# Attention batches reordered: low-rank heads, then sink heads, then top-k heads

**Trace summary.** How to read it: one execution, slowest core, us unless ns; L and a number is a source line. 1 busy time by engine, 2 the same in 40 slices (tenths; PEclk the granted TensorE clock), 3 DMA queues, 4 the chain that set the end, 5 groups by cost and what they waited for, 6 DMA issues and landing times.

```text
span 3697.1 us, 42010 instructions
## 1 busy us (share of the span) xinstructions
PE 3342.4 (90%) x14542; PEld 2627.9 (71%) x14542; DVE 1970.5 (53%) x3088; ACT 1412.5 (38%) x2064; POOL 290.9 (8%) x203
## 2 busy tenths in 40 slices
PE   8797898887978989799988899989998999979998
PEld 6566776765666767588866688867886767658886
DVE  5754676468546764554455544455344343455343
ACT  4453566444535664322222222232223444432221
POOL 0001122300011223000010000010001000010000
PEclk9778999997799999899989899989998989989998
DMA  3101588421014985132312132323233212013232
GB/s 118 43 1 58 179 299 302 153 69 43 1 57 159 313 300 173 54 99 88 105 52 72 63 104 89 100 71 123 92 103 108 86 35 69 23 46 95 93 98 78
DMA packets 174972, 389.47 MB, mean 105 GB/s; under 512 B 11313, under 2 KB 70065, under 8 KB 174193
## 3 DMA queue, kind: packets, MB, share of 16 engines
q1 hardware_dynamic: 173424, 377.45, 31.2%
q0 software_dynamic: 1408, 10.23, 0.8%
HBM read 381.34 MB, written 6.29 MB: 105 GB/s over the span
## 4 chain that ended last, share of the span: by engine, by line
PE 71%; DVE 13%; DMA 6%; ACT 4%; DVEq 3%; issue 2%; POOL 0%; SPq 0%; ACTq 0%; POOLq 0%
PE ps L519 19%; PE ps L521 18%; PE ps L520 18%; DMA gate_up_stage<-in_w_gu 6%; PE ps L596 4%; DVE moe_lo L1618 4%; PE ps L618 3%; PE ps L602 2%; ACT moe_hi L956 2%; PE ps L698 2%; PE ps L767 1%; PE ps L569 1%; PE ps L661 1%; PE ps L586 1%; DVE tmp L1820 1%
## 5 line engine op out<-in xcount | busy, mean ns | idle before, releaser
L1308 DVE TENSOR_TENSOR w_lo<-w_stage,w_hi 128x1024 fp32r<-128x1024 f32 (+3 forms) x360 | 461.6, 1282 | 928.0 <-ACT w_hi L956 925.1
L519 PE MATMUL ps<-xs_hi,w_hi 128*128 128x512 f32 (+2 forms) x2032 | 825.1, 406 | 116.0 <-DVE xs_lo L1808 75.7
L521 PE MATMUL ps<-xs_hi,w_lo 128*128 128x512 f32 (+2 forms) x2032 | 814.1, 401 | 0.0
L520 PE MATMUL ps<-xs_lo,w_hi 128*128 128x512 f32 (+2 forms) x2032 | 812.9, 400 | 0.0
L956 ACT ACTIVATE w_hi<-w_stage 128x1024 fp32r<-128x1024 f32 (+3 forms) x360 | 393.2, 1092 | 1062.4 <-PE ps L521 1050.5
L519 PEld LDWEIGHTS ps<-xs_hi,w_hi 128*128 128x128 f32 (+2 forms) x2032 | 389.0, 191 | 240.8 <-issue 86.3
L521 PEld LDWEIGHTS ps<-xs_hi,w_lo 128*128 128x128 f32 (+2 forms) x2032 | 390.0, 192 | 91.0
L520 PEld LDWEIGHTS ps<-xs_lo,w_hi 128*128 128x128 f32 (+2 forms) x2032 | 390.9, 192 | 85.3
L1618 DVE TENSOR_TENSOR moe_lo<-gate_up_stage,moe_hi 128x1024 fp32r<-128x1024 f32 x224 | 281.5, 1296 | 132.1 <-ACT moe_hi L956 131.7
L519 PE MATMUL ps<-h_hi,w_hi 128*128 128x512 f32 x704 | 276.6, 393 | 0.0
L521 PE MATMUL ps<-h_hi,w_lo 128*128 128x512 f32 x704 | 276.3, 392 | 0.0
(11 more groups left out here) (324 smaller groups left out, 4752.5 us busy)
## 6 DMA issues: line engine op xcount, KB each, us to landing
gate_up_stage<-in_w_gu SPq DMA_DIRECT2D x112, 1024.0 KB, 5.8
w_stage<-in_f_gu SPq DMA_DIRECT2D x174, 512.0 KB, 3.5
down_stage<-in_w_dn SPq DMA_DIRECT2D x112, 512.0 KB, 5.2
w_stage<-in_f_dn SPq DMA_DIRECT2D x64, 704.0 KB, 4.0
w_stage<-in_w_in SPq DMA_DIRECT2D x30, 512.0 KB, 3.5
w_stage<-in_d_qk SPq DMA_DIRECT2D x24, 512.0 KB, 3.5
w_stage<-in_w_out SPq DMA_DIRECT2D x16, 512.0 KB, 3.5
w_stage<-in_d_v SPq DMA_DIRECT2D x12, 512.0 KB, 3.5
```

Of the source, the lines that this page charges most:

```text
L519: pe.matmul(o, lh, rh, start=start, stop=False)
L520: pe.matmul(o, lh, rl_, start=False, stop=False)
L521: return pe.matmul(o, ll, rh, start=False, stop=stop)
L1308: tt(w_lo[:, s, 0:n], stage[:, s, 0:n], w_hi[:, s, 0:n].bitcast(F32), ALU.subtract).then_inc(w_split, 1)
```

**Starting point.**

- median of 3 runs: 3694.38 us (3687.59 to 5898.83)
- the profiled execution: time: 3698.91 us
- the profiled execution: span: 3697.1 us
- mean granted TensorE clock: 0.917
- busy: PE, PEld, DVE, ACT, POOL: 90%, 71%, 53%, 38%, 8%
- chain that ended last: PE, DVE, DMA, ACT: 71%, 13%, 6%, 4%

**Computes.**

```python
for l in range(DEPTH):                     # DEPTH = 2
    h = jnp.einsum('bsd,dc->bsc', x, w_in[l])
    a_q, a_k, a_v, b_q, b_k, b_v, i_q, i_k, i_w, c_q, c_kv, c_kr = split_cols(h)
    o_a = sliding_window_sink_attn(...)    # 8 heads, window 128, one sink logit for each head
    o_b = indexer_sparse_attn(...)         # 4 heads, each query keeps its top 128 keys by an index score
    q_c = jnp.einsum('bsr,rc->bsc', rms_norm(c_q, c_q_norm_g[l]), w_uq[l])
    kv_c = jnp.einsum('bsr,rc->bsc', rms_norm(c_kv, c_kv_norm_g[l]), w_ukv[l])
    o_c = mla_attn(...)                    # 4 low-rank heads, causal, 96 features for q and k, 64 for v
    mix = jnp.concatenate([o_a, o_b, o_c], axis=-1)
    x = layer_norm(DEEPNORM_ALPHA * x + jnp.einsum('bsm,md->bsd', mix, w_out[l]), ln1_g[l], ln1_b[l])
    x = layer_norm(DEEPNORM_ALPHA * x + moe_ffn(...), ln2_g[l], ln2_b[l])
```

**Change tried.** The generator of the batches yields the low-rank heads first, then the sink heads, then the top-k heads. Each batch of sink heads carries its own number, nth, which takes the place of the batch's number in the two waits that count those batches. The rounds stay with the first 25 iterations.

```diff
         def batches():
             for qt in range(NT):
+                yield dict(sinks=False, tiles=slice(6, 8), at=qt * P, units=[
+                    dict(q=qc[0:96, h, qt * P:qt * P + P], keys=[(kc[0:96, h, 0:qt * P + P], 0)],
+                         W=(qt + 1) * P, mask=mask_c[:, (3 - qt) * P:T], scale=96 ** -0.5, sink=None, col=h, o=64 * h,
+                         v=[vc[:, b, 64 * h:64 * h + 64] for b in range(qt + 1)]) for h in range(4)])
+            for qt in range(NT):
                 k0 = max(qt - 1, 0)
-                yield dict(sinks=True, tiles=slice(0, 4), at=qt * P, units=[
+                yield dict(sinks=True, nth=qt, tiles=slice(0, 4), at=qt * P, units=[
...
-            for qt in range(NT):
-                yield dict(sinks=False, tiles=slice(6, 8), at=qt * P, units=[
-                    dict(q=qc[0:96, h, qt * P:qt * P + P], keys=[(kc[0:96, h, 0:qt * P + P], 0)],
-                         W=(qt + 1) * P, mask=mask_c[:, (3 - qt) * P:T], scale=96 ** -0.5, sink=None, col=h, o=64 * h,
-                         v=[vc[:, b, 64 * h:64 * h + 64] for b in range(qt + 1)]) for h in range(4)])
             for qt in range(NT):
                 yield dict(sinks=False, tiles=slice(4, 6), at=qt * P, units=[
...
-                        act.wait_ge(sink_in, l * NT + B + 1)
+                        act.wait_ge(sink_in, l * NT + BA[B]["nth"] + 1)
...
-                        v.wait_ge(sink_done, l * NT + B + 1)
+                        v.wait_ge(sink_done, l * NT + ba["nth"] + 1)
```

**Effect.** Change in run time: +1.8%.

The changed kernel took 3763.53 us (median of 4 runs, 3754.73 to 3768.12) against 3701.53 us before. The ratio is 1.0182, 95% interval 1.0152 to 1.0211: slower by 1.8%. One of the four executions of the kernel before was in a slow state (5898.83 us) and is left out of the ratio, which is therefore not the quotient of the two medians. The profiled execution's span is 3763.6 us, 66.5 us more than before.

A forecast was written before the change was run, and what follows sets the result against it. Attention was taken as bound by TensorE at its granted clock, with VectorE's rounds weighing on the low-rank heads; 12 to 18 plus about 4 us a layer, less an early rise, gave about 32 us: 3726 us, range 3682 to 3758.

The forecast's parts named there:

- the stage would be longer: Attention stage, both layers: longer by 16 to 22 us a layer, less what an early clock rise saves, about 32 us in all.
- the forecast's 16 to 22 us a layer: Attention stage: the low-rank heads' 12 to 18 us and the top-k heads' about 4 us, sink heads no gain.
- the ramp that the low-rank heads paid: Start of the top-k heads, after the sink heads: they begin at the lower clock and pay about 4 us.
- the sink heads would lose the clock and run at 2.62 us a unit: Sink heads, now after the low-rank heads: the clock falls again in the first eight; the rest run at 2.62 us as before.
- The reason given: First eight sink heads: one block wide with a round each, they leave TensorE so idle that the clock falls.
- No gain: Sink heads behind the low-rank heads: at 2.62 us a unit as before, they save nothing.
- would grow by 12 to 18 us: Low-rank heads, 25.05 us before, with 16 top-k rounds now beside them: longer by 12 to 18 us a layer.
- the 43 us of TensorE's work at half rate: Low-rank heads: TensorE's own work is some 43 us if the clock stays at 0.50 for all of them.
- VectorE's 37 us: Low-rank heads: 32 us for 16 units with mask and round, plus an estimated 5 us for normalising and splitting four batches.
- The way to the other side: Clock rises in low-rank heads, holds through sink heads: 16 us less a layer at best, 3664 us; no separate chance given.

**Why the prediction was wrong.**

The main cause of the 1.8%: the heads with top-k masks now follow the sink heads, inherit a granted clock of 0.50 (1.2 GHz) and do not raise it as long as their scores are contracted over 64 rows. They take 57.6 us a layer instead of 34.0, which is 47 of the 67.5 us that the two attention stages grew. Two interventions on the changed kernel show it. With those scores over 128 rows (the sum of two heads' scores, otherwise the same instructions) the clock rose inside their first batch, they took 29.1 us, and the kernel 3708.86 us. With a burst of dense matmuls of 6.62 us among them, behind seven of their scores, and 64 rows as before, they took 44 to 45 us, burst included, and the kernel 3735.14 us.

- That the stage would be longer, because 16 rounds now stand beside the low-rank heads and the top-k heads begin at the lower clock: forecast 3726 us, measured 3763.53. The direction held; the size was about half, and the time lies above the range, which ended at 3758. Even this nearness is in part luck: of the forecast's 16 to 22 us a layer, 12 to 18 were a term that measured 3.4 (low-rank heads), none stood for the sink heads, which grew by 5.9 in layer 0, and 4 stood for the top-k heads, which grew by 23.6.
- "The top-k heads then begin at the lower clock and pay the ramp that the low-rank heads paid, about 4 us": this is the step that failed. There was no ramp, and the term is 23.6 us a layer. The forecast took the rise of the clock in the kernel before for something that any head would bring about after a few units. It belongs to the low-rank heads, whose scores have 96 rows: in the order of before, with these contracted over 64 rows, the clock stayed at 0.50 through low-rank and top-k heads alike and the kernel took 104 us more. Units that keep TensorE 100% busy in the profile need not raise the clock: it was so from 200 to 310 us of the changed kernel, at 0.50. The Trainium skill ("TensorE: Matmul & The Clock Gate", section "What's actually happening") says that the throttled state is the default and that activity releases it. If the busy share of the profile is taken for that activity, these 110 us do not agree; but the profile models the ends of matmuls, so its busy share is no proof that the array was busy all the time.
- That the sink heads would lose the clock and run at 2.62 us a unit: right, to the digit (224.11 to 226.73). The reason given, narrow units with a round each that leave TensorE idle, is shown only in part: with nine of the eleven rounds behind the first sink mask left out the clock fell all the same, in layer 1 some 4 us behind the last round. TensorE still had waits there (busy 1.56 of the 2.00 us before the fall), so it is neither shown nor excluded that idle time of TensorE loses the clock. "No gain" was short, too: the sink heads took 78.6 us instead of 72.7 in layer 0.
- That the low-rank heads, with 16 rounds beside them, would grow by 12 to 18 us: the term was too large. From first mask to first mask they grew by 3.4 us. The clock rose early in them (1.00 by 160 us, down once more at 166 to 168), so the 43 us of TensorE's work at half rate never came up. That sum was itself a little high: in the kernel before the low-rank heads ran at half rate from 225.11 to about 234 us, which is 9 us and not 7, and would make it 41. VectorE's 37 us were an overestimate: units with a round over 384 keys follow each other every 1.69 to 1.82 us and units with a round over 512 keys every 2.22, but the first three masks have no round, and the whole part took 28.4 us. Part of the growth shows up behind them: low-rank and sink heads together take 9.3 us more in layer 0 and 11.1 in layer 1. Leaving out nine rounds beside sink heads took 2.1 and 5.5 us of that away; what is left was not taken apart by a run.
- The way to the other side, that the clock rises in the low-rank heads and holds through the sink heads: it rose and did not hold in this order, neither with eleven rounds behind the first sink mask nor with two. No other order with the sink heads behind the low-rank heads was run.

What stays open: whether the number of rows by itself matters to the clock, or what goes with it. A unit of the narrowest top-k heads at 0.50 lasts 1.60 us with 128 rows (259.55 to 261.15) and 2.19 us with 64 (258.48 to 260.67 in the changed kernel), so the array also works more densely in time. At the full clock the unit of 512 keys lasts 1.80 us with 128 rows, 1.81 with 96 (the low-rank heads of the kernel before) and 2.20 with 64, and half of that difference lies in the products and transposes, which have 128 rows in all three. So the going back and forth between instructions over 64 and over 128 rows, which only the 64-row units have, is as good a candidate as the number of rows; no run had the one without the other. Running all odd heads over the same half of the rows as the even ones changed nothing (3766.31 us); in that run the clock of layer 0 rose at about 308 us, 4.6 us behind the last scores over 64 rows and ahead of the dense matmuls.

Also open is why top-k heads hold a clock that sink heads, with 64 rows too, lose. Where top-k heads held it, TensorE was busy 10.00 of 10 us (250 to 260 us of the kernel before); where sink heads lost it, 8.02 of 10 (180 to 190 us of the changed kernel). The widths differ as well, and no run separates the two.

**What to carry to other kernels.**

In a stage that TensorE bounds, look at the granted clock of each part of it before its parts are reordered: the clock is a state that one part hands to the next, and a part may be able to hold it without being able to raise it. Here the part that raises it (96 rows) has to stand directly ahead of the parts with 64 rows that can hold it; with the order sinks, top-k, low-rank the same instructions cost 23.9 us more a layer than with sinks, low-rank, top-k. A ramp seen in one place of a profile is no price for a ramp in another, if the instructions that ran there are of another shape.

**What the runs showed of the hardware.**

- TensorE can be 100% busy in the profile for over 100 us and stay at a granted clock of 0.50 (200 to 310 us of the changed kernel, float32 scores over 64 rows). The same heads over 128 rows brought it to 1.00 within their first four units (scores of 128 columns at 0.64 us at 261.15, at 0.39 us at 263.57).
- The same 64-row top-k heads held a clock of 1.00 for 27 us when they got it from the low-rank heads (first scores at 249.50, last ended at 276.62 us of the kernel before), and held it behind a burst of dense matmuls. The sink heads, with 64 rows too, had lost it by 10 us behind their first mask, with eleven rounds behind that mask and with two.
- At the full clock a unit whose scores have 64 rows is dearer than one with 128 rows and the same columns: with 512 keys it took 2.20 us against 1.80, of which the scores 1.05 against 0.86. The rest is in the products and transposes behind them, the same in both. With 96 rows the unit took 1.81 us.
